# Local attention's eight heads taken in pairs, on row halves for the scores and column halves for the values

### What does this kernel compute?

```python
scores = jnp.einsum('bnqkgd,bnskd->bnkgqs', qb, k_band) * (SWA_HD ** -0.5)
scores = jnp.where(mask, scores + alibi, -1e30)
probs = jax.nn.softmax(jnp.concatenate([scores, sink], -1), -1)[..., :-1]
out = jnp.einsum('bnkgqs,bnskd->bnqkgd', probs, v_band)
...
merged = sigmoid(gate_r) * y_r + sigmoid(gate_s) * (out @ w_swa_o)
```

### What was edited?

Two heads of a pair alternate: their scores lie on rows 0 to 63 and 64 to 127 of the operands and go to two different banks; their values go to output partitions 0 to 63 and 64 to 127 of bank 2. A pair's scores come in two halves (128 and 256 columns, then 256 and 256). The first pair's second half goes to banks 2 and 3. There are four weight buffers for two and two transposed buffers for one, the second head's transposes wait for the first head's copies, and output's copy and low part cover 128 partitions once per pair. `TAKEN` has four groups of gate units: before the first transposes, between the two heads' transposes, before the values, and behind them.

```diff
-        sPb = at("sPb", [P, 2, 896], F32, A + 68)
-        sPT = at("sPT", [P, 896], F32, A + 76)
+        sPb = [at(f"sPb{i}", [P, 896], F32, A + o) for i, o in enumerate((68, 71.5, 132, 135.5))]
+        sPT = [at(f"sPT{i}", [P, 896], F32, A + o) for i, o in enumerate((76, 44))]
...
-        TAKEN = (2, 5, 8, 11, 14, 16, 19, 22, 24)
-        SB = ((0, 256, P), (0, 0, 2 * P), (1, 0, 2 * P), (1, 256, 2 * P))
+        TAKEN = ((3, 4, 6, 8), (8, 10, 12, 14), (14, 16, 18, 20), (20, 21, 22, 24))
+        SB = ((256, P), (0, 2 * P), (0, 2 * P), (256, 2 * P))
...
+            def scores(p, half):
+                if 2 * p + half > 1:
+                    pe.wait_ge(sx_l, 2 * p + half)
+                for i in (2 * half, 2 * half + 1):
+                    o, n = SB[i]
+                    for e in range(2):
+                        r = slice(HD * e, HD * e + HD)
+                        mm = pe.matmul(ps[:, e + (2 if (p, half) == (0, 1) else 0), o:o + n], sqT[r, p, i * P:(i + 1) * P],
+                                       skT[r, p // 2, (i + 1) * P - n:(i + 1) * P], start=True, stop=True)
                 mm.then_inc(fx_qk, 1)
...
+            def turn(h):
+                pe.wait_ge(fx_pn, H1 + h + 1)
+                if h % 2:
+                    pe.wait_ge(fx_pA, H1 + h)
+                    pe.wait_ge(fx_pD, H1 + h)
+                elif h:
+                    pe.wait_ge(fx_lo, h // 2)
+                for k_ in range(7):
+                    tr = pe.transpose(ps[:, 2 + k_ // 4, (k_ % 4) * P:(k_ % 4 + 1) * P],
+                                      sPb[h % 4][:, k_ * P:(k_ + 1) * P], ident[:, :])
+                tr.then_inc(fx_t, 1)
...
+            def values(p):
+                pe.wait_ge(fx_pA, H1 + 2 * p + 2)
+                pe.wait_ge(fx_pD, H1 + 2 * p + 2)
+                vc = slice(128 + HD * (p // 2), 128 + HD * (p // 2) + HD)
                 for i in range(T):
+                    o = [ps[HD * e:HD * e + HD, 2, i * P:(i + 1) * P] for e in range(2)]
                     if i:
+                        for e in range(2):
+                            pe.matmul(o[e], skv[:, i - 1, vc], sPT[e][:, SO[i]:SO[i] + P], start=True, stop=False)
                     c0 = SO[i] + (P if i else 0)
+                    for e in range(2):
+                        mm = pe.matmul(o[e], skv[:, i, vc], sPT[e][:, c0:c0 + P], start=i == 0, stop=True)
                 mm.then_inc(fx_pv, 1)
...
+            scores(0, 0)
+            scores(0, 1)
+            gates(0, TAKEN[0][0])
+            for p, (u0, u1, u2, u3) in enumerate(TAKEN):
+                if p + 1 < len(TAKEN):
+                    scores(p + 1, 0)
+                turn(2 * p)
+                gates(u0, u1)
+                turn(2 * p + 1)
+                if p + 1 < len(TAKEN):
+                    scores(p + 1, 1)
+                gates(u1, u2)
+                values(p)
+                gates(u2, u3)
...
 # ScalarE
+            for p, (u0, u1, u2, u3) in enumerate(TAKEN):
+                if p == 1:
...
+                w.upto(U["gr1"] + 8 + u0)
+                transposed(2 * p)
+                w.upto(U["gr1"] + 8 + u1)
+                if p == 2:
...
+                transposed(2 * p + 1)
+                if p + 1 < len(TAKEN):
+                    weights(2 * p + 2)
+                    weights(2 * p + 3)
+                w.upto(U["gr1"] + 8 + u2)
+                output(p)
...
 # VectorE
+            for p, (u0, u1, u2, u3) in enumerate(TAKEN):
+                if p + 1 < len(TAKEN):
+                    logits(p + 1, 0)
+                w.upto(U["gr1"] + 8 + u0)
+                transposed(2 * p)
+                w.upto(U["gr1"] + 8 + u1)
+                transposed(2 * p + 1)
+                if p + 1 < len(TAKEN):
+                    logits(p + 1, 1)
+                    maxima(2 * p + 2)
+                    maxima(2 * p + 3)
+                w.upto(U["gr1"] + 8 + u2)
+                if p + 1 < len(TAKEN):
+                    normalize(2 * p + 2)
+                    normalize(2 * p + 3)
+                output(p)
```

More of the change, by code:

```diff
@@ L205, in bass_two_blocks @@
         sst = at("sst", [P, 3, T, 10], F32, A + 96)
-        sfst = at("sfst", [P, 5, 2, 4], F32, A + 97)
+        sfst = at("sfst", [P, 5, 4, 4], F32, A + 97)
         ssqr = at("ssqr", [P, 512], F32, A + 98)
@@ L562, in PE_B2 @@
             pe.wait_ge(kT_done, DC + SKV)
[L564 to L570, removed]
-                mm.then_inc(fx_qk, 1)
[L573 to L576, removed]
+            def scores(p, half):
[7 more added lines that the diff above has]
+                                       skT[r, p // 2, (i + 1) * P - n:(i + 1) * P], start=True, stop=True)
+                mm.then_inc(fx_qk, 1)
@@ L577, in values @@
+            def values(p):
+                pe.wait_ge(fx_pA, H1 + 2 * p + 2)
+                pe.wait_ge(fx_pD, H1 + 2 * p + 2)
+                vc = slice(128 + HD * (p // 2), 128 + HD * (p // 2) + HD)
                 for i in range(T):
-                    o = ps[HD * (h % 2):HD * (h % 2) + HD, 2, i * P:(i + 1) * P]
+                    o = [ps[HD * e:HD * e + HD, 2, i * P:(i + 1) * P] for e in range(2)]
                     if i:
-                        pe.matmul(o, skv[:, i - 1, vc], sPT[:, SO[i]:SO[i] + P], start=True, stop=False)
+                        for e in range(2):
+                            pe.matmul(o[e], skv[:, i - 1, vc], sPT[e][:, SO[i]:SO[i] + P], start=True, stop=False)
@@ L581, in values @@
                     c0 = SO[i] + (P if i else 0)
-                    mm = pe.matmul(o, skv[:, i, vc], sPT[:, c0:c0 + P], start=i == 0, stop=True)
+                    for e in range(2):
+                        mm = pe.matmul(o[e], skv[:, i, vc], sPT[e][:, c0:c0 + P], start=i == 0, stop=True)
                 mm.then_inc(fx_pv, 1)
@@ L595, in gates @@
                     mm.then_inc(unit_used, 1)
[L597 to L613, removed]
+            scores(0, 0)
[12 more added lines that the diff above has]
+                gates(u2, u3)
+            pe.wait_ge(fx_lo, SH // 2)
             pe.wait_ge(yr_lo, RH)
@@ L666, in weights, with output @@
                 act.wait_ge(fx_nm, NG_ * H1 + h + 1)
+                b_ = h % 4
                 for i in range(T):
                     n = P if i == 0 else 2 * P
-                    act.activation(sPb[:, h % 2, SO[i]:SO[i] + n], sPb[:, h % 2, SO[i]:SO[i] + n], ACT.Exp,
-                                   bias=sfst[:, 1, h % 2, i:i + 1], accum_out=sfst[:, 2, h % 2, i:i + 1])
-                act.activation(sfst[:, 3, h % 2, :], sfst[:, 1, h % 2, :], ACT.Exp, bias=col("sink", h)).then_inc(fx_exp, 1)
+                    act.activation(sPb[b_][:, SO[i]:SO[i] + n], sPb[b_][:, SO[i]:SO[i] + n], ACT.Exp,
+                                   bias=sfst[:, 1, b_, i:i + 1], accum_out=sfst[:, 2, b_, i:i + 1])
+                act.activation(sfst[:, 3, b_, :], sfst[:, 1, b_, :], ACT.Exp, bias=col("sink", h)).then_inc(fx_exp, 1)
             def transposed(h):
                 act.wait_ge(fx_t, H1 + h + 1)
[L676 to L683, removed]
+                if h >= 2:
+                    act.wait_ge(fx_pv, H1 // 2 + h // 2)
+                act.activation(sPT[h % 2][:, 0:512], ps[:, 2, :], ACT.Copy).then_inc(fx_pA, 1)
+            def output(p):
+                act.wait_ge(fx_pv, H1 // 2 + p + 1)
+                act.activation(ysh[:, p, :], ps[:, 2, :], ACT.Copy).then_inc(fx_hi, 1)
             w.upto(U["gr1"] + 7)
@@ L689, in ACT_B2 @@
             weights(0)
-            for h in range(SH):
-                if h == 2:
+            weights(1)
+            for p, (u0, u1, u2, u3) in enumerate(TAKEN):
+                if p == 1:
                     for j in range(4):
                         copy(gr[:, 4 + j, :], ps[:, 4 + j, :], "gr1", ACT.Sigmoid)()
-                if h == 5:
+                w.upto(U["gr1"] + 8 + u0)
+                transposed(2 * p)
+                w.upto(U["gr1"] + 8 + u1)
+                if p == 2:
                     for j in range(4):
                         copy(gs[0][:, j, :], ps[:, 4 + j, :], "gs0", ACT.Sigmoid)()
[L697 to L701, removed]
+                transposed(2 * p + 1)
[4 more added lines that the diff above has]
+                output(p)
             w.upto(U["ro0"] + 8)
@@ L814, in DVE_B2, with logits @@
             w.upto(U["gr1"] + 7)
[L816 to L830, removed]
+            def logits(p, half):
+                dve.wait_ge(fx_qk, NG_ * H1 + 2 * p + half + 1)
+                if half == 0:
+                    dve.wait_ge(sbias_loaded, 16)
+                for e in range(2):
+                    h = 2 * p + e
+                    if half == 0:
+                        if p >= 2:
+                            dve.wait_ge(fx_t, H1 + h - 3)
+                        dve.tensor_tensor(sPb[h % 4][:, 0:128], ps[:, e, 256:384], sbias[:, h, 128:256], ALU.add)
+                        ins = dve.tensor_tensor(sPb[h % 4][:, 128:384], ps[:, e, 0:256], sbias[:, h, :], ALU.add)
```

(32 more changed lines are left out.)

### Where does the old version spend its time?

The page is one execution under the profiler, slowest core; times in us unless marked ns, Lnnn a source line. Parts: engine busy times, 40 slices in busy tenths (PEclk is TensorE's granted clock), DMA queues, the critical chain, the costliest instruction groups (busy, mean ns, idle before and its releaser), DMA issues.

```text
span 1611.8 us, 20985 instructions
## 1 busy us (share of the span) xinstructions
PE 1541.6 (96%) x7452; PEld 1119.1 (69%) x7452; DVE 808.8 (50%) x1469; ACT 618.8 (38%) x1178; POOL 142.6 (9%) x160
## 2 busy tenths in 40 slices
PE   7999999989999999999999999999997999999958
PEld 6777788745887888888887888777785333333337
DVE  4857765677235665664324357553656122222256
ACT  4656633576225555453224323454235100000033
POOL 1014200010000000000000001000001122222110
PEclk9999999999999999999999999999998999999979
DMA  5423233220323333333333323212263999999441
GB/s 204 126 85 98 79 118 99 79 65 23 92 84 99 98 93 97 97 98 98 96 87 105 99 73 98 66 59 66 79 226 119 410 411 401 389 382 379 178 176 53
DMA packets 93409, 232.94 MB, mean 145 GB/s; under 512 B 15632, under 2 KB 15888, under 8 KB 89104
## 3 DMA queue, kind: packets, MB, share of 16 engines
q1 hardware_dynamic: 79872, 209.75, 38.2%
q0 software_dynamic: 13168, 21.87, 4.1%
q10 hardware_dynamic: 288, 0.23, 0.0%
HBM read 282.05 MB, written 16.84 MB: 185 GB/s over the span
## 4 chain that ended last, share of the span: by engine, by line
PE 88%; DVE 7%; ACT 3%; issue 1%; DMA 1%; POOL 0%; SPq 0%; DVEq 0%; ACTq 0%; POOLq 0%
PE ps L350 21%; PE ps L352 21%; PE ps L351 21%; PE ps L994 11%; PE ps L1013 5%; PE ps L976 1%; DVE acc L2032 1%; PE ps L459 1%; ACT Pb L1921 1%; PE ps L569 1%; DVE lo L345 1%; PE ps L1697 1%; PE ps L1685 1%; PE ps L1555 1%; PE ps L1671 1%
## 5 line engine op out<-in xcount | busy, mean ns | idle before, releaser
L345 DVE TENSOR_TENSOR lo<-raw,hi 128x512 fp32r<-128x512 f32 x288 | 197.7, 710 | 268.2 <-ACT hi L335 267.8
L335 ACT ACTIVATE hi<-raw 128x512 fp32r<-128x512 f32 x288 | 176.2, 632 | 370.3 <-PE ps L352 369.7
L350 PE MATMUL ps<-HTh,lo 128*128 128x512 f32 x688 | 270.2, 393 | 4.8 <-DVE HTl L423 3.6
L352 PE MATMUL ps<-HTh,hi 128*128 128x512 f32 x688 | 267.9, 389 | 0.0
L351 PE MATMUL ps<-HTl,hi 128*128 128x512 f32 x688 | 267.7, 389 | 0.0
L350 PEld LDWEIGHTS ps<-HTh,lo 128*128 128x128 f32 x688 | 129.1, 188 | 34.2 <-DVE HTl L423 3.4
L352 PEld LDWEIGHTS ps<-HTh,hi 128*128 128x128 f32 x688 | 129.1, 188 | 27.4
L351 PEld LDWEIGHTS ps<-HTl,hi 128*128 128x128 f32 x688 | 129.2, 188 | 25.9
L350 PE MATMUL ps<-hi,HTl 128*128 128x512 f32 (+1 forms) x352 | 138.6, 394 | 0.5 <-ACT zs L1791 0.4
L352 PE MATMUL ps<-hi,HTh 128*128 128x512 f32 (+1 forms) x352 | 135.2, 384 | 0.0
L351 PE MATMUL ps<-lo,HTh 128*128 128x512 f32 (+1 forms) x352 | 134.9, 383 | 0.0
(11 more groups left out here) (388 smaller groups left out, 2526.3 us busy)
## 6 DMA issues: line engine op xcount, KB each, us to landing
raw<-in_wstream SPq DMA_DIRECT2D x384, 256.0 KB, 2.7
slot<-in_wexp SPq DMA_DIRECT2D x64, 1024.0 KB, 14.1
slot<-in_wexp SPq DMA_DIRECT2D x16, 2048.0 KB, 15.0
cum<-cum_d POOLq DMA_DIRECT2D x16, 256.0 KB, 3.7
fcb<-fc_d POOLq DMA_DIRECT2D x16, 256.0 KB, 3.8
YG<-ye_d SPq DMA_DIRECT2D x4, 1024.0 KB, 8.9
X<-in_x SPq DMA_DIRECT2D x4, 512.0 KB, 5.6
xg_d<-xn POOLq DMA_DIRECT2D x4, 512.0 KB, 4.2
```

What stands on the lines that cost most here:

```text
L335: act.activation(hi[:, i % RING, :], raw[:, i % RING, :], ACT.Copy).then_inc(hi_ready, 1)
L345: dve.tensor_tensor(lo[:, i % RING, :], raw[:, i % RING, :], hi[:, i % RING, :].bitcast(F32), ALU.subtract).then_inc(lo_ready, 1)
L350: pe.matmul(o, al, bh, start=start, stop=False)
L352: return pe.matmul(o, ah, bh, start=False, stop=stop)
```

### What were the times without the change?

| what | value |
|---|---|
| time, median of 3 (lowest to highest) | 1612.58 us (1612.26 to 1613.28) |
| the profiled execution: its own time, and its span | 1613.59 us, span 1611.8 us |
| TensorE busy in the whole span | 1541.6 us (96%) |
| VectorE, ScalarE busy in the whole span | 808.8 us (50%), 618.8 us (38%) |
| scores (L569), 1008 to 1120 us, busy | 11.7 us (256 columns, 48 records) and 3.9 us (128 columns, 16) |
| values (L582, L580), same stretch, busy | 12.6 us (64 records) and 9.2 us (48) |
| TensorE's waits in that stretch: ScalarE's gate sigmoid; VectorE's low output part | 1.3 us, once; 1.4 us, once |

### What did the forecast say?

The prediction took TensorE to bound the kernel in the local attention. Savings per pair of 1.46 us (scores) and 1.72 us (values) made 12.7 us over four pairs, with waits about unchanged: 1600.0 us, 1596.5 to 1605.0 in 8 of 10.

### Faster or slower?

Faster: a run takes 0.91% less time than it did.

The changed kernel takes 1599.01 us (median of 4, 1597.98 to 1599.37) beside 1612.93 us (median of 4) for the kernel before: 13.9 us less, ratio 0.9909, 95% interval 0.9896 to 0.9922. Its span is 1596.6 us. In 16 further runs of the kernel before, which shared a chip with the experiments, its median was again 1612.93 us (1611.40 to 1613.78).

What follows compares the result with a forecast made beforehand.

Steps and rivals of the forecast that it cites:

- TensorE bounds the stretch: Local attention: TensorE's blocks follow each other with two short waits, so its time for scores and values lies on the path.
- Pairs of 128-column pieces overlap: Local attention's scores and values: two heads run side by side as in the first block's attention, saving 12.7 us over four pairs.
- Scores save 5.8 us and values 6.9: Local attention, four pairs: scaled from the first block's attention, scores save 1.46 us and values 1.72 us per pair.
- The stretch has two waits, 1.3 and 1.4 us: TensorE in the local attention: waits stay about the same; normalizing and second-gate sigmoids can each hold it about a microsecond.
- The way to the other side: Local attention: 128-column pieces do not overlap and longer chains make TensorE wait about 2 us per pair, ending near 1620 us; slower 0.04.

### Why was the prediction right?

The forecast was 1600.0 us, 12.6 us under the 1612.6 us known then; measured were 1599.0 us, 13.9 us under the 1612.9 us measured beside it. The main cause is that two heads on different halves of TensorE's array run side by side: with the pairs taken one head after the other and all else kept, the kernel took 1608.6 us, so 9.6 of the 13.9 us went. Undoing it for the values alone cost 5.2 us, for the scores alone 4.2 us. The other 4.3 us belong to the new order: 1.1 us are shorter waits, and most of the rest is saved inside the blocks of scores and values, in part still by overlap where two heads meet.

- *TensorE bounds the stretch, and what it saves there reaches the end.* Right: the stretch from the first score to the output projections went from 103.22 to 89.17 us, and the time fell by 13.9.
- *Pairs of 128-column pieces overlap as well as the longer ones of the first block's attention.* This was the doubtful step, taken from another stage with pieces up to 512 columns. It held: seven pieces of 128 columns for each of two heads took 1.68 us where one head took 1.67. The Trainium skill, "TensorEngine Tiling (Array Packing)", section Theoretical Speedup, gives up to twofold for a dimension of at most 64; this trace agrees, with two heads in the time of one for the values, and 1.93 us for two heads' scores beside 1.72 us for one.
- *Scores save 5.8 us and values 6.9.* Measured 6.25 and 6.64. Both had been scaled in proportion from the first block's attention, as if no part of a block's time were fixed. The second score block was scaled from 0.85 us for 384 columns to 1.13 us for 512 and took 1.07; by the two measured blocks (0.86 and 1.07 us) 128 columns cost 0.21 us and about 0.2 us of a block is fixed, an estimate that also fits the first pair's scores, whose 896 columns stand in one block of 1.72 us. The values, scaled down from 1280 columns to 1.62 us, took 1.68. One term came out 0.4 us too small and the other 0.2 us too large, so their sum of 12.7 us beside 12.9 owes part of its closeness to luck.
- *The stretch has two waits, 1.3 and 1.4 us, and they stay about as they are.* This step was mis-sized. Only the 1.41 us on the low part of the attention's output lay in the stretch; the other, 1.26 us on a sigmoid, came later, ahead of the second output projection, and stands there in both kernels. In the stretch the 1.41 us went and 0.95 us on the second gate's sigmoids came, about the microsecond that had been allowed for them; that is 0.46 us to the good. Normalizing two heads ahead of the output cost no wait, having 1.4 us to spare. That, and 0.7 us of gaps between fewer blocks, is what the forecast lacked.
- *The way to the other side: no overlap, and waits of 2 us per pair.* The overlap did not fail. The waits are real in the variant where the two gate units run ahead of the values: TensorE then waits 2.6, 2.6, 3.5 and 1.4 us for VectorE, 10.1 us in all, and the kernel takes 1611.4 us.

### What carries over to other kernels?

Where a matmul uses half of the array's rows or columns, pair two that lie on opposite halves and alternate them one instruction at a time; a stage that already does so shows in the trace what it is worth. Then see that what follows the pair, now twice as much at once (two heads' normalizing and output), still fits under work that TensorE has anyway, and place that other work behind the pair: with two gate units moved from behind each pair's values to ahead of them, 12.4 of the 13.9 us were lost here. When a step makes TensorE wait, count the clock too, not only the wait.

### What did the runs show of the hardware?

In the variant with no gate units behind the values, three waits of 2.61, 2.61 and 3.46 us were followed by stretches at a granted clock of 0.78, 0.78 and 0.67. Right behind the first wait it was 0.50, the lower of TensorE's two levels (1.2 of 2.4 GHz): seven transposes took 1.73 us, not 0.98, and 512-column matmuls 0.63 us, not 0.39; behind the second and third wait the transposes still ran at speed (0.96 and 0.95 us) and the gate matmuls slowed a little later. In this execution, the longest of ten, each of the three waits cost another 1.6 us that way. The Trainium skill, "TensorE: Matmul & The Clock Gate", Part 1, tells of the two levels and that the lower follows idleness; the trace agrees for these three waits. Behind the fourth wait of the same kernel, 1.42 us, the clock was 1.00. The clock also varies from execution to execution: in the ten of this variant the mean clock ran from 0.981 (1617.5 us) to 0.986 (1609.9 us). The wait of 0.95 us in the changed kernel left the clock of the whole stretch at 1.00, and behind the wait of 1.41 us in the kernel before it was 1.00 too.

Matmuls of opposite halves overlap even where two blocks merely meet: two heads' values in turn took 2.82 us, not the 3.34 of two separate blocks, and around the meeting point records of the two lines, which within one head come 0.22 us after each other, start within 0.01 us. Four score matmuls of one head and four of the other in turn took 2.47 us, not 3.44. A part of both differences is the start of a block that falls away; no run parts it off.
